# Moving one weight remainder to GpSimd and swapping two VectorE steps at the start of a mixture of experts

**Profile.** How to read it: one execution, slowest core, us unless ns; L and a number is a source line. 1 busy time by engine, 2 the same in 40 slices (tenths; PEclk the granted TensorE clock), 3 DMA queues, 4 the chain that set the end, 5 groups by cost and what they waited for, 6 DMA issues and landing times.

```text
span 830.7 us, 11115 instructions
## 1 busy us (share of the span) xinstructions
PE 818.7 (99%) x3811; PEld 678.6 (82%) x3811; DVE 578.6 (70%) x675; ACT 450.3 (54%) x459; POOL 74.8 (9%) x73
## 2 busy tenths in 40 slices
PE   9999999999999999999999999999999999999996
PEld 8888888888888888888888888888888888888873
DVE  5877444434457885432456588898899889899968
ACT  4655524434466663333233333677877887878640
POOL 1000000100000000000000000632211111100121
PEclk9999999999999999999999999999999999999999
DMA  7332334553233333324522926599999999999582
GB/s 225 89 104 83 101 96 146 191 176 101 81 97 101 101 98 105 94 86 137 160 81 80 354 97 254 185 346 413 400 393 393 394 392 387 397 385 388 220 314 106
DMA packets 112354, 173.45 MB, mean 209 GB/s; under 512 B 7418, under 2 KB 90019, under 8 KB 100550
## 3 DMA queue, kind: packets, MB, share of 16 engines
q1 hardware_dynamic: 106502, 159.80, 54.5%
q0 software_dynamic: 5824, 13.30, 4.2%
HBM read 163.49 MB, written 16.30 MB: 216 GB/s over the span
## 4 chain that ended last, share of the span: by engine, by line
PE 93%; DVE 4%; DMA 2%; issue 1%; ACT 0%; DVEq 0%; ACTq 0%
PE psA L713 8%; PE psA L712 8%; PE psA L711 8%; PE psA L898 7%; PE psA L900 7%; PE psA L899 7%; PE psB L713 6%; PE psB L711 6%; PE psB L712 6%; PE psB L925 3%; PE psB L923 3%; PE psB L924 3%; PE psD L713 2%; PE psD L711 2%; PE psC L713 2%; PE psC L711 2%
## 5 line engine op out<-in xcount | busy, mean ns | idle before, releaser
L1625 DVE TENSOR_TENSOR elo<-est,ehi 128x2048 fp32r<-128x2048 f32 x94 | 210.9, 2286 | 22.8 <-ACT ehi L1238 22.7
L1238 ACT ACTIVATE ehi<-est 128x2048 fp32r<-128x2048 f32 x94 | 176.9, 1917 | 37.2 <-DMA est<-in_w_exp_down_dram 24.2
L1410 DVE TENSOR_TENSOR wlo<-wst,whi 128x1024 fp32r<-128x1024 f32 (+1 forms) x75 | 93.8, 1251 | 84.9 <-ACT whi L1065 84.2
L1065 ACT ACTIVATE whi<-wst 128x1024 fp32r<-128x1024 f32 (+1 forms) x75 | 80.8, 1078 | 77.1 <-PE psB L713 30.7
L898 PE MATMUL psA<-ehi,xe_hi 128*128 128x512 f32 x256 | 101.5, 396 | 0.6 <-DVE xe_lo L1846 0.5
L900 PE MATMUL psA<-ehi,xe_lo 128*128 128x512 f32 x256 | 99.9, 390 | 0.0
L899 PE MATMUL psA<-elo,xe_hi 128*128 128x512 f32 x256 | 99.7, 389 | 0.0
L711 PE MATMUL psB<-xT_hi,whi 128*128 128x512 f32 x208 | 81.0, 390 | 0.0
L713 PE MATMUL psB<-xT_hi,wlo 128*128 128x512 f32 x208 | 80.9, 389 | 0.0
L712 PE MATMUL psB<-xT_lo,whi 128*128 128x512 f32 x208 | 80.9, 389 | 0.0
L898 PEld LDWEIGHTS psA<-ehi,xe_hi 128*128 128x128 f32 x256 | 48.2, 188 | 10.6 <-issue 1.2
(11 more groups left out here) (377 smaller groups left out, 1533.9 us busy)
## 6 DMA issues: line engine op xcount, KB each, us to landing
est<-in_w_exp_gate_dram SPq DMA_DIRECT2D x32, 1024.0 KB, 12.2
est<-in_w_exp_up_dram SPq DMA_DIRECT2D x32, 1024.0 KB, 11.2
est<-in_w_exp_down_dram SPq DMA_DIRECT2D x32, 1024.0 KB, 12.5
wst<-in_w_in_dram SPq DMA_DIRECT2D x59, 512.0 KB, 3.9
wst<-in_w_branch_r_dram SPq DMA_DIRECT2D x8, 640.0 KB, 4.3
ys<-zero POOLq DMA_DIRECT2D x8, 512.0 KB, 2.9
wst<-in_w_branch_a_dram SPq DMA_DIRECT2D x8, 512.0 KB, 3.5
o_st<-in_w_out_dram SPq DMA_DIRECT2D x8, 512.0 KB, 4.4
```

Source lines behind the costliest of these rows:

```text
L1065: A(whi[p][:, 0:K, :], wst[p][:, 0:K, :], ACT.Copy).then_inc(w_hi, 1)
L1238: A(ehi[s][:], est[s][:], ACT.Copy).then_inc(gu_hi if s < 4 else d_hi, 1)
L1410: V.tensor_tensor(wlo[p][:, 0:K, :], wst[p][:, 0:K, :], whi[p][:, 0:K, :], ALU.subtract).then_inc(w_lo, 1)
L1625: V.tensor_tensor(elo[s][:], est[s][:], ehi[s][:], ALU.subtract).then_inc(gu_lo if s < 4 else d_lo, 1)
```

**Old kernel.**

| what | value |
|---|---|
| time, median of 3 runs | 833.64 us (832.77 to 835.39) |
| profiled execution | 832.31 us, span 830.7 us |
| TensorE (PE) busy | 818.7 us, 99% |
| VectorE (DVE) busy | 578.6 us, 70% |
| ScalarE (ACT) busy | 450.3 us, 54% |
| GpSimd (POOL) busy | 74.8 us, 9% |
| weight remainders of the experts, L1625 on VectorE | 94 of 2286 ns |
| weight roundings of the experts, L1238 on ScalarE | 94 of 1917 ns |
| chain that ended last | PE 93%, DVE 4%, DMA 2% |

**Computes.**

```python
def grouped_moe(x, w_router, b_router, w_gate, w_up, w_down):
    bsz, s, d = x.shape
    xt = x.reshape(bsz * s, d)
    gates = shared_group_router(xt, w_router, b_router).astype(x.dtype)
    out = jnp.zeros_like(xt)
    for e in range(N_EXPERTS):
        h = jax.nn.silu(xt @ w_gate[e]) * (xt @ w_up[e])
        out = out + gates[:, e:e + 1] * (h @ w_down[e])
    return out.reshape(bsz, s, d)
```

**Modification.** GpSimd waits for the first high part of down and then computes the remainder of tile 4 of expert 0, ahead of its first gather. VectorE leaves that tile out and instead waits for its semaphore before it makes the remainder of tile 5, which counts up the same semaphore. In the same edit VectorE makes the remainder of expert 1's tile 1 ahead of the remainder of expert 1's rows, where it had come behind it.

```diff
@@ GpSimd
+            pool.wait_ge(d_hi, 1)
+            nc.gpsimd.tensor_tensor(elo[4][:], est[4][:], ehi[4][:], ALU.subtract).then_inc(d_lo, 1)
             pool.wait_ge(x1_stored, 16 * TT)
             for e in (1, 2):
                 pool.wait_ge(pick_done, e)
@@ VectorE
             e_rest(1, 0)
             picked(3)
+            e_rest(1, 1)
             dve.wait_ge(xe_h, 2)
             V.tensor_tensor(xe1_lo[:], psC[0][:].rearrange("p a (k c) -> p (a k) c", c=P), xe1_hi[:],
                             ALU.subtract).then_inc(xe_l, 1)
-            e_rest(1, 1)
@@ VectorE
             hidden(0, first=True)
             e_rest(1, 2)
             e_rest(1, 3)
-            e_rest(0, 4)
             hidden_rest(0)
+            dve.wait_ge(d_lo, 1)
             e_rest(0, 5)
             e_rest(2, 0)
             e_rest(2, 1)
```

**After the run.** Run time went up by 0.59%.

The kernel after the change took 838.96 us (median of 4 runs, 838.12 to 839.54) against 833.81 us before (4 runs), a ratio of 1.0059 with a 95% interval of 1.0041 to 1.0078. That is 5.15 us lost, with 3.4 to 6.5 us inside the interval. The two profiled executions lie farther apart, 830.7 and 837.9 us of span, as one was at the fast end of its kernel's runs and the other at the slow end.

What follows compares the result with a forecast made beforehand. TensorE was taken to bound the stretch, nearly without a gap from 511 us on. The swap's 0.65 us cost minus the 0.75 us gain gave about -0.1 us, so 833.5 us, range 832.2 to 835.0.

Steps and rivals of the forecast that it cites:

- the only gain there is the 0.75 us that it waits for VectorE before expert 2: Before expert 2's gate product: TensorE waits for VectorE's hb and xe_lo, about 0.75 us lost, which goes away.
- The swap costs 0.65 us before expert 1: At expert 1's start: xe1_lo comes behind the second remainder, so TensorE starts at 531.8 instead of 531.13, 0.65 us later.
- the 0.76 us in which it had waited for xe_hi: On VectorE before expert 1: 0.76 us of waiting gained back, not needed once GpSimd carries one tile.
- GpSimd takes about 4.8 us for the tile: GpSimd's half weight tile of 128x2048: 510.3 to near 515.2, before its first gather at 519.3; needed only at 543.
- The step that failed: On VectorE ahead of expert 2: one remainder of three, 2.23 us, is taken away, so VectorE comes early.
- The way to slower: VectorE's short steps, 510.5 to 515.7: stretched by a third, expert 0 about 1 us later, 835.3 us; all slower 0.07.

**Why the prediction was wrong.**

The prediction was 833.5 us, no change, with 832.2 to 835.0 as its range; the kernel took 838.96 us.

**The main cause of the loss: GpSimd's subtraction shut VectorE out until its end, at the moment when TensorE was waiting for VectorE.** The subtraction ran from 510.17 to 514.68. One `first_by` step of VectorE, which picks out expert 0's rows, began at 510.54 and took 4218 ns instead of 280, ending 0.08 us behind GpSimd. TensorE waited 4.09 us for it instead of 0.16. With the move to GpSimd alone the kernel took 840.16 us, and with the swap alone 833.82 us against 833.87 before it. With `first_by` reading its row from PSUM instead of SBUF, the four steps took 1.13 us inside GpSimd's subtraction, the next step with two reads from SBUF took the wait (3.84 us instead of 0.75), and the kernel took 835.65 us. The Trainium skill, "SBUF — State Buffer", section "Who interferes with whom", says that VectorE shares one pair of SBUF ports with GpSimd as an exclusive lock, needed by a VectorE instruction that has two SBUF inputs against a GpSimd instruction that reads SBUF, or that runs in a mode over two ports, and that the second to issue "**fully blocks** (not throttle)". By that rule, the traces agree: the 4218 ns and the 3.84 us end 0.08 and 0.55 us behind GpSimd's instruction, and the PSUM form went free. That `first_by`, with its one operand in SBUF, ran in such a mode is not shown by a trace.

**A second part of it: TensorE's clock fell during the wait.** With TensorE idle from about 510.8 to 514.91, the granted clock averaged 0.96 over 511 to 514 us, 0.50 over 514 to 518 (the lower level) and 0.57 over 518 to 521, all 1.00 before, and the row selection took 9.19 us instead of 6.49. With 14 more filler matmuls in the waiting time, and the wait of VectorE left as it was, the clock was 1.00 from 511 to 524 us, the selection's 54 records took 6.27 us, and the kernel took 836.32 us: 2.64 us of the loss were the clock, and the 2.45 us left (836.32 - 833.87) are the wait together with the swap. Over whole executions the clock averaged 0.992 to 0.994 in the changed kernel's four runs and 0.995 to 0.997 in the seven with the fillers. In the pair of traces the wait's 3.93 us (4.09 - 0.16) and the clock's 2.70 us, less 0.2 us by which the routing ended earlier, put expert 1's rows 6.45 us late; the swap's 0.69 us and the 0.88 us won back before expert 2 leave 6.26 us. The medians differ by 5.15 us (3.4 to 6.5), so the traces' terms are at the upper end of what the runs show. Why they come to 1.1 us more than the medians is open; a wait for weights at the last expert lies between 0 and 1.92 us in six traces, whatever the kernel.

Point by point:

- *TensorE bounds the stretch, and the only gain there is the 0.75 us that it waits for VectorE before expert 2.* Right about the place. The transposes take 0.39 us where nothing is in the way, not the 0.48 us that was taken off, so the stall was 0.82 us (1.21 - 0.39). It is gone in the changed kernel, and TensorE's delay against the kernel before shrank from 7.14 to 6.26 us, by 0.88.
- *The swap costs 0.65 us before expert 1.* Right: TensorE waited 0.82 us for xe_lo there, and the delay grew from 6.45 to 7.14 us, by 0.69. Alone, the swap was neutral, because it also lets VectorE make up the 0.76 us in which it had waited for xe_hi, which removes the stall before expert 2 without GpSimd: from the transposes to the first matmul it is 0.39 us in that trace. The prediction gave that 0.76 us no worth, since GpSimd's help was to remove the stall; either does it alone, as it is 0.39 us with the move alone too.
- *GpSimd takes about 4.8 us for the tile, starting at 510.3, before its first gather and long before the result is needed.* Right about the time and the place: 4.51 us from 510.17, 0.3 us shorter than forecast (4.8 us is twice the 2.40 us of a step on 128x1024, so it stands for the whole tile and not for half of one). What followed from it did not hold.
- *The step that failed: VectorE is rid of 2.23 us of work, and GpSimd's instruction over VectorE's short steps adds nothing to the sum.* This overlap was left out of the sum that gave 833.5 us. In its place VectorE stood still for 3.9 us in one step, and TensorE with it. Even counted on VectorE alone the move is a loss: 2.28 us of work given away, 3.94 us of waiting (4.22 - 0.28) taken in.
- *The way to slower: the two engines stretch each other by a third, TensorE starts expert 0 about 1 us late, and the time is 835.3 us.* It named the right place and the right steps, but gave them the wrong form and size, and all ways to slower together a chance of 0.07. The stretching by a third had been taken as a sharing of speed; it is a wait for the end of the other's instruction, as long as whatever is left of it. The prediction had also left out that a wait of TensorE can cost more than its own length.

The kernel before held hints for both. At the end of its trace, where GpSimd adds and VectorE normalises:

```profile
809.19 4.85 POOL L640 TENSOR_TENSOR yg<-yg,yg 128x1024 f32<-128x1024 f32 x2 [0.65 <-DMA yg<-ys]
```

```profile
809.32 0.15 DVE L1679 TENSOR_SCALAR stat<-stat 128x1 f32<-128x1 f32 x1
809.94 0.27 DVE L1688 TENSOR_SCALAR stat<-stat 128x1 f32<-128x1 f32 x1
810.45 1.28 DVE L1695 SCALAR_TENSOR_TENSOR yg<-psC,stat,ln_gb 128x1024 f32<-128x1024 f32 x1
...
813.41 1.72 DVE L1699 SCALAR_TENSOR_TENSOR yg<-yg,stat,ln_gb 128x1024 f32<-128x1024 f32 x1
...
818.70 1.28 DVE L1699 SCALAR_TENSOR_TENSOR yg<-yg,stat,ln_gb 128x1024 f32<-128x1024 f32 x1
```

A step of VectorE with two SBUF inputs, begun at 813.41 while GpSimd's last addition ran until 814.04, took 1.72 us, where the same step took 1.28 us at 818.70 with GpSimd at rest; the step that reads one side from PSUM took the same time beside GpSimd as without it (1.28 us at 810.45 and at 815.74). Steps with one small SBUF operand, of 128x1 elements, were not held up there either (0.15 and 0.27 us, as at 818.63 and 820.09). And the filler matmuls ahead of the routing's end are there in the program, 12 and 2 of them, at the one place where TensorE has to wait.

**What to carry to other kernels.**

Before work goes from VectorE to GpSimd, lay GpSimd's instruction over VectorE's timeline and ask of each VectorE step under it whether it works from SBUF to SBUF. Two kinds waited here: steps with two large operands from SBUF (3.84 us instead of 0.75), and a comparison with one, from bf16 to f32 on 128x128 elements (4.22 us instead of 0.28). Steps that read PSUM, and tiny ones on 128x1 elements, did not. The first step that waits does so until GpSimd's instruction ends, so the price is what is left of the instruction and not a percentage. A long GpSimd instruction (here 4.5 us) belongs where VectorE is idle or works out of PSUM, not over a run of short steps on which the matmuls depend. And a new wait of several us on TensorE is priced with the clock that it loses: here 2.7 us on top of 3.9.

**What was not expected of the hardware.**

- What VectorE's step reads decides whether it waits. The same comparison on 128x128 elements took 0.34 us, inside GpSimd's instruction, when it read f32 from PSUM, and 4.2 us when it read bf16 from SBUF (0.28 us with GpSimd at rest).
- Order decides who waits. With the move alone GpSimd started at 510.67: the `first_by` steps begun at 510.28 and 510.49 took 0.28 us each, and the one begun at 510.68 took 4.58 us. The other way round fits too, though no run tested it: GpSimd's gather at 525.33 before the change, begun while VectorE made a weight remainder (524.47 to 526.75), took 2.31 us and ended 0.9 us behind that remainder, where the gather at 519.31 took 1.09 us.
- TensorE's clock did not fall after every wait. A wait of 1.43 us for the routing, just ahead, left it at 1.00 with the swap alone, as did one of 2.30 us with `first_by` reading PSUM; with 4.09 us of waiting it fell in the changed kernel's trace, and in that of the move alone (3.91 us of waiting, 0.69 over 511 to 518 us). Nor did it need a wait to fall: over 504 to 511 us it was 0.76 in three of the six traces, the kernel before among them, with TensorE busy for 6.87 to 7.00 of the 7.00 us. Why is not shown.
